# One-hots shared with ScalarE, four gate products and three pooling products moved, in a one-layer decoder step

## The diff under test

1. Of the first part's 16 gate products of the S5 branch, four (`ZA_IN_S5`) are computed among the state-space units of the sample tokens, and their sigmoids are kept in `outT[0]` until the mixer uses them.
2. Of the second part's eight pooling-input products, the last three are taken out of the loop over the selection heads and computed behind it, before the state space.
3. The plain one-hots are made by ScalarE as `relu(1 - 4 * |slot - lane|)`, in two kinds of passes (`Abs`, `Relu`), no longer by VectorE with `is_equal`; they have three buffers, not two. ScalarE's copies of a round are issued two rounds behind the one-hots.
4. VectorE takes three gathered steps for every four rounds, not two, so 16 more steps are done before the dense stretch; the last head's steps come in part between the softmax's request and its use.

```diff
+UB_IN_HEADS = 5
+ZA_IN_S5 = 4
-HOT, SLOT_ROWS = PH, PH + 2048
+HOT, SLOT_ROWS = (PH, PH + 1024, PH + 2816), PH + 2048
-AFTER_HOTS = AFTER_LATE + 32
+AFTER_HOTS = AFTER_LATE + 48
 def after_hot(b):
-    return AFTER_LATE + 2 * b + 2
+    return AFTER_LATE + 3 * b + 3
...
# TensorE, s5(0), sample tokens
                     for unit in range(NB):
                         if unit == 1:
                             s5_in(2, NS)
+                        main16(hT[0])
                         s5_out(unit, NS)
# TensorE, mixer
-                for m in range(8):
+                for i in range(8):
+                    rest = p == 0 and 2 * i >= ZA_IN_S5
+                    if rest:
+                        main16(hT[p])
                     if p == 0:
-                        main16(hT[p])
                         ada()
+                    if rest:
                         main16(hT[p])
                     main8(yaT[p])
# TensorE, heads
                 scores(hd, 0, 0, acc.n - 1)
+                if hd < UB_IN_HEADS:
+                    main16(hT[1])
+                    scores(hd, 1, 0, acc.n - 1)
+                else:
+                    scores(hd, 1, 0, acc.n)
+            for m in range(UB_IN_HEADS, KW):
                 main16(hT[1])
-                scores(hd, 1, 0, acc.n - 1)
             s5(1)
# TensorE, one-hots
                 pe.wait_ge(s["onehot_ready"], q + 1)
+                pe.wait_ge(s["plain_ready"], q + 1)
# ScalarE
             s5(0)
+            for m in range(ZA_IN_S5):
+                read(outT[0][:, m, :], ACT.Sigmoid)
             mixer(0)
...
+            act.wait_ge(s["slot_rows_in"], 1)
+            for q in range(TP // 4):
+                if q >= 3:
+                    act.wait_ge(s["g_made"], q - 2)
+                plain = hot[q % 3][0]
+                for j in range(4):
+                    n = 4 * q + j
+                    own.did(fn(plain[:, j, :], lane, ACT.Abs, scale=-1.0, bias=slot_rows[:, 1, n:n + 1]))
+                if q >= 2:
+                    gates_out(q - 2)
+                own.settle()
+                fn(plain, plain, ACT.Relu, scale=-4.0, bias=lane[:, 1:2]).then_inc(s["plain_ready"], 1)
+            for q in range(TP // 4 - 2, TP // 4):
+                gates_out(q)
# VectorE
             for hd in range(HEADS):
                 head(hd, 1)
-                steps(AFTER_OUT + 5 * hd + 5)
+                if hd < HEADS - 1:
+                    steps(AFTER_OUT + 5 * hd + 5)
...
             dve.sem_inc(s["late_ready"], 1)
+            steps(AFTER_LATE - 4)
             dve.wait_ge(s["late_exp"], 1)
...
             dve.sem_inc(s["slots_laid"], 1)
+            steps(AFTER_LATE)
...
             for q in range(TP // 4):
-                if q >= 2:
-                    dve.wait_ge(s["g_made"], q - 1)
-                did(tt(hot[q % 2][0], bc(lane, 1, 4), bc(slot_rows[:, 1, 4 * q:4 * q + 4], 2, 128), ALU.is_equal))
+                if q >= 3:
+                    dve.wait_ge(s["g_made"], q - 2)
                 for j in range(4):
                     n = 4 * q + j
-                    did(ts(hot[q % 2][1][:, j, :], lane, slot_rows[:, 0, n:n + 1], slot_rows[:, 2, n:n + 1],
+                    did(ts(hot[q % 3][1][:, j, :], lane, slot_rows[:, 0, n:n + 1], slot_rows[:, 2, n:n + 1],
                            ALU.is_equal, ALU.mult))
                 settle()
                 dve.sem_inc(s["onehot_ready"], 1)
                 if q % 4 == 3:
                     steps(after_hot(q // 4))
```

More of the change, by code:

```diff
@@ L117 @@
 onehot_ready g_made g_read h_read gate_done sum_read dense_done buf_used act_ready gelu_ready acc_ready fin_in
-fin_sum fin_row fin_out rows_made fold_read block_made block_read za_in""".split()
+fin_sum fin_row fin_out rows_made fold_read block_made block_read za_in slot_rows_in plain_ready""".split()
 class Count:
@@ L325, in layer @@
         own_sum = V(OWN_SUM, D)
-        hot = [(V3(HOT + 1024 * j, 4, 128), V3(HOT + 1024 * j + 512, 4, 128)) for j in range(2)]
+        hot = [(V3(at, 4, 128), V3(at + 512, 4, 128)) for at in HOT]
         slot_rows = V3(SLOT_ROWS, 3, TP)
@@ L411, in _ @@
                         whole(w_q, 2 * hd + 1)
-                        whole(w_in, KW + hd)
+                        if hd < UB_IN_HEADS:
+                            whole(w_in, KW + hd)
+                    for m in range(UB_IN_HEADS, KW):
+                        whole(w_in, KW + m)
                 for m in range(KD):
@@ L417, in _ @@
                     if p == 1:
+                        whole(w_in, KD + m)
+                if p == 0:
+                    for m in range(ZA_IN_S5):
                         whole(w_in, KD + m)
@@ L436, in _ @@
                 for i in range(8):
+                    rest = p == 0 and 2 * i >= ZA_IN_S5
+                    if rest:
+                        whole(w_in, KD + 2 * i)
                     if p == 0:
-                        whole(w_in, KD + 2 * i)
                         whole(w_ada, SC2 + 8 + i)
+                    if rest:
                         whole(w_in, KD + 2 * i + 1)
@@ L941, in one_hots @@
                 for i in range(4):
-                    last = mm(GATE[q % 4][:, 128 * i:128 * i + 128], hot[q % 2][0][:, i, :], hot[q % 2][1][:, i, :],
+                    last = mm(GATE[q % 4][:, 128 * i:128 * i + 128], hot[q % 3][0][:, i, :], hot[q % 3][1][:, i, :],
                               start=True, stop=True)
@@ L1123, in mixer @@
                 for i in range(8):
-                    if p == 0:
+                    rest = p == 0 and 2 * i >= ZA_IN_S5
+                    if rest:
                         if i > 1:
@@ L1173, in _ @@
                 query(1, 0, pairs.n)
-                read(ubT[1][:, hd, :], ACT.Copy)
+                if hd < UB_IN_HEADS:
+                    read(ubT[1][:, hd, :], ACT.Copy)
                 pairs.step(2)
+            fn(ustage, uaT[1][:, :, 0:L], ACT.Copy).then_inc(s["staged"], 1)
+            for m in range(UB_IN_HEADS, KW):
+                read(ubT[1][:, m, :], ACT.Copy)
             done("ub_ready")
-            fn(ustage, uaT[1][:, :, 0:L], ACT.Copy).then_inc(s["staged"], 1)
             s5(1)
@@ L1248, in _, with gates_out @@
             act.wait_ge(s["gt2_saved"], 32)
-            for b in range(16):
-                if b >= 2:
+            def gates_out(q):
+                b, i = q // 4, q % 4
+                if i == 0 and b >= 2:
                     act.wait_ge(g_stored[b % 2], 16 * (b // 2))
[L1252 to L1261, removed]
+                if q % 6 == 0:
+                    hidden(PER + 2 + q // 6)
+                act.wait_ge(s["g_made"], q + 1)
+                fn(gate_stage[b % 2].rearrange("p (c t j) -> p t c j", c=16, t=16)[:, 4 * i:4 * i + 4],
+                   GATE[q % 4].rearrange("p (t c j) -> p t c j", t=4, c=16), ACT.Copy).then_inc(s["g_read"], 1)
+                if i == 3:
+                    act.wait_ge(s["g_read"], 4 * b + 4)
+                    act.dma_start(gates[:, :, 16 * b:16 * b + 16, :].rearrange("c p t j -> p c (t j)"),
+                                  gate_stage[b % 2].rearrange("p (c w) -> p c w", c=16)).then_inc(g_stored[b % 2], 16)
+            act.wait_ge(s["slot_rows_in"], 1)
[12 more added lines that the diff above has]
+                gates_out(q)
             for m in range(PER + 13, 2 * PER):
@@ L1787, in mixer @@
                 for i in range(8):
-                    if p == 0:
+                    rest = p == 0 and 2 * i >= ZA_IN_S5
+                    if rest:
                         acc.step(2)
                     for j in range(2):
-                        gated(2 * i + j, j, sig(p, 2 * (i % 2) + j) if p == 0 else za_gate(2 * i + j))
+                        m = 2 * i + j
+                        gated(m, j, za_gate(m) if p == 1 else sig(p, 2 * (i % 2) + j) if rest else outT[0][:, m, :])
                     if p == 1:
@@ L1803, in keys_columns @@
                 signal("keys_laid")
-            acc.n = 2 + KD + KD
+            acc.n = 2 + KD + KD + ZA_IN_S5
             mixer(0)
@@ L2003, in _ @@
             pf.did(cp(slot_rows[:, 2, :], Z[:, 0:256]))
-            settle()
-            pf.settle()
+            signal("slot_rows_in")
             for q in range(TP // 4):
-                if q >= 2:
-                    dve.wait_ge(s["g_made"], q - 1)
-                did(tt(hot[q % 2][0], bc(lane, 1, 4), bc(slot_rows[:, 1, 4 * q:4 * q + 4], 2, 128), ALU.is_equal))
+                if q >= 3:
+                    dve.wait_ge(s["g_made"], q - 2)
                 for j in range(4):
                     n = 4 * q + j
-                    did(ts(hot[q % 2][1][:, j, :], lane, slot_rows[:, 0, n:n + 1], slot_rows[:, 2, n:n + 1],
+                    did(ts(hot[q % 3][1][:, j, :], lane, slot_rows[:, 0, n:n + 1], slot_rows[:, 2, n:n + 1],
                            ALU.is_equal, ALU.mult))
```

## The program it belongs to

```python
h = rmsnorm(x, g1) * (1 + sc1) + sh1            # sh1, sc1, gt1, ... = silu(c) @ w_ada + b_ada
u_a, u_b, z_ga, z_gb = split(h @ w_in)          # 1024, 1024, 2048, 2048 columns
y_a = s5_state_space(u_a)                       # diagonal recurrence over time, GELU, GLU
y_b = causal_pooling(u_b)                       # windows 2, 4, 8, 16, then a linear map per group
merged = sigmoid(z_ga) * (y_a @ p_a) + sigmoid(z_gb) * (y_b @ p_b)
x += gt1 * (merged @ w_out)
h2 = rmsnorm(x, g2) * (1 + sc2) + sh2
# per token and head (8 heads): top 16 of 128 keys in each half, top 16 of the 256 pairs
expert, gate = top16(h2 @ w_q, keys)            # expert = 128 * first key + second key
x += gt2 * sum(gate * gelu(h2 . peer_u[expert]) * peer_v[expert])   # 128 experts per token
out = rmsnorm(x, g_final)
```

## The kernel as it stood

| | before |
|---|---|
| median of 3 runs | 4015.51 us (4012.32 to 4016.28) |
| profiled execution, its span | 4009.65 us, 4007.9 us |
| TensorE busy | 3695.4 us (92%) |
| VectorE busy | 2499.8 us (62%) |
| ScalarE busy | 301.7 us (8%) |
| moved by DMA | 1256.80 MB, mean 314 GB/s |
| chain that ended last | DMA 35%, TensorE 34%, VectorE 25%, issue 5% |

### Profiler output for the unedited kernel

One profiled execution on the slowest core, in us unless ns is written; L12 is line 12 of the kernel. 1 busy time (PEld: TensorE's weight loads), 2 busy tenths in 40 slices (PEclk: granted clock), 3 DMA queues, 4 the chain that ended last, 5 costly groups with the idle time before them and its releaser, 6 DMA issues.

```text
span 4007.9 us, 50946 instructions
## 1 busy us (share of the span) xinstructions
PE 3695.4 (92%) x21387; PEld 3119.8 (78%) x21387; DVE 2499.8 (62%) x4074; ACT 301.7 (8%) x767; POOL 748.7 (19%) x627
## 2 busy tenths in 40 slices
PE   6899799999997999999986789999999999999998
PEld 4677577777786888887875678888888888888887
DVE  3319930012389998776888857666666666666665
ACT  1010010011000001101001200000000000000000
POOL 1000000000000222232322223222223222222220
PEclk7899899999998999999998899999999999999999
DMA  9565345465354678997886989999999999999996
GB/s 329 213 250 190 138 151 189 168 253 210 128 197 147 256 279 331 420 378 289 322 325 242 309 314 421 421 421 421 421 419 417 421 421 393 421 421 421 421 401 252
DMA packets 207212, 1256.80 MB, mean 314 GB/s; under 512 B 20183, under 2 KB 56015, under 8 KB 56694
## 3 DMA queue, kind: packets, MB, share of 16 engines
q1 hardware_dynamic: 84631, 611.24, 39.4%
q0 software_dynamic: 85360, 613.98, 37.7%
q10 hardware_dynamic: 36992, 28.31, 2.2%
HBM read 1225.96 MB, written 27.85 MB: 313 GB/s over the span
## 4 chain that ended last, share of the span: by engine, by line
DMA 35%; PE 34%; DVE 25%; issue 5%; POOL 1%; ACT 0%; DVEq 0%; SPq 0%; ACTq 0%; POOLq 0%
DMA arena<-peer_v,arena 21%; PE banks L616 20%; DMA arena<-peer_u,arena 11%; PE banks L913 9%; DVE arena L1333 4%; DVE arena L1343 3%; PE banks L639 2%; PE banks L598 1%; DVE arena L1631 1%; DMA arena<-w_ada 1%; DVE arena L2012 1%; PE banks L942 1%; DMA arena<-x_rows 1%; DVE arena L1863 1%; DVE arena L1856 1%
## 5 line engine op out<-in xcount | busy, mean ns | idle before, releaser
L913 PE MATMUL banks<-arena 128*128 128x256 f32 x8192 | 1801.7, 382 | 65.3 <-DVE arena L2036 37.0
L913 PEld LDWEIGHTS banks<-arena 128*128 128x128 f32 x8192 | 1567.5, 192 | 291.8 <-issue 75.4
L616 PE MATMUL banks<-arena 128*128 128x256 f32 (+1 forms) x6432 | 1518.5, 396 | 14.0 <-DMA arena<-w_out 4.5
L616 PEld LDWEIGHTS banks<-arena 128*128 128x128 f32 x6432 | 1218.2, 191 | 277.0 <-issue 16.9
L1343 DVE SCALAR_TENSOR_TENSOR arena<-arena 128x2048 f32<-128x2048 f32 x285 | 670.1, 2351 | 386.7 <-DMA arena<-peer_v,arena 385.5
L1333 DVE SCALAR_TENSOR_TENSOR arena<-arena 128x2048 f32<-128x2048 f32 x288 | 654.0, 2292 | 170.1 <-DMA arena<-peer_u,arena 163.4
L546 POOL DMA_INDIRECT arena<-peer_u,arena x288 | 416.5, 1446 | 1837.0 <-DVE arena L1333 1167.1
L546 POOL DMA_INDIRECT arena<-peer_v,arena x288 | 307.0, 1066 | 838.9 <-DVE arena L1343 754.1
L1209 ACT ACTIVATE arena<-banks 128x256 f32<-128x256 f32 x128 | 48.8, 384 | 1421.6 <-PE banks L913 1421.6
L1007 ACT ACTIVATE arena<-banks 128x288 f32<-128x288 f32 (+1 forms) x160 | 63.7, 398 | 991.0 <-PE banks L616 952.4
L598 PE MATMUL banks<-arena 128*128 128x128 f32 (+4 forms) x413 | 73.9, 314 | 69.4 <-DVEq L2000 28.8
(11 more groups left out here) (275 smaller groups left out, 1605.7 us busy)
## 6 DMA issues: line engine op xcount, KB each, us to landing
arena<-peer_ut SPq DMA_DIRECT2D x128, 1024.0 KB, 9.3
arena<-peer_vd SPq DMA_DIRECT2D x128, 1024.0 KB, 9.1
arena<-w_ada SPq DMA_DIRECT2D x96, 1024.0 KB, 7.2
arena<-w_in SPq DMA_DIRECT2D x96, 1024.0 KB, 4.9
arena<-w_out SPq DMA_DIRECT2D x32, 1024.0 KB, 9.0
arena<-peer_wq SPq DMA_DIRECT2D x32, 1024.0 KB, 4.9
arena<-w_proj_b SPq DMA_DIRECT2D x16, 1024.0 KB, 6.7
arena<-w_proj_a SPq DMA_DIRECT2D x16, 1024.0 KB, 7.9
```

Source lines behind the costliest of these rows:

```text
L616: last = mm(out, w, src[:, b, :], start=k == 0, stop=k == len(blocks) - 1)
L913: last = mm(dense_out(m), slab16[j][:, k, :], rows[:, k, :], start=k == 0, stop=k == KD - 1)
```

## Timing with the edit

Change in run time: -1.3%.

The changed kernel takes 3964.38 us (median of 4 runs, 3955.38 to 3967.69) against 4015.9 us before (4 runs, 4012.32 to 4017.49): a ratio of 0.9869, 95% interval 0.9851 to 0.9888. The profiled execution took 3967.69 us, the longest of the four; that of before took 4009.65 us. So the two traces differ by 42 us, the medians by 51.5 us, and the traces account for the 42.

A forecast was written before the change was run, and what follows sets the result against it. Three stages, different limits: VectorE in the first state space, VectorE's one-hots and steps, then full DMA engines beside near-saturated TensorE. 4015.5 - 22 - 25 = 3968 us, with 4 us for stalls 3972 us, range 3948 to 3998.

The forecast's parts named there:

- The gate products, 32 us moved, 10 handed back, 22 gained: First part's state space: four gate products of 8.03 us fill TensorE's idle gaps; last output 10 us later; net about 22 us gained.
- The pooling-input products, 0: Loop over the heads: three products leave a chain on VectorE for a TensorE gap before the second state space; counted 0.
- The stretch behind the one-hots, 25 of 40 us let through: Behind the one-hots: 16 rows fewer take 40 us from full DMA engines; nearly saturated TensorE lets about 25 us through.
- The one-hot stage keeps its length, 4 us for stalls: One-hot stage: stays at 199 us, DMA share rising from 0.83 to nearly 1; stalls between three engines priced at 4 us.
- Taking the plain ones away pays for 16 more gathered rows: One-hot stage: VectorE's 44.3 us of plain one-hots removed cover 16 more gathered rows of 2.29 us (37 us).
- The rival, ScalarE as the pace of the rounds at 4.1 us each: One-hot stage: ScalarE's copies wait for dense products; stage 262 us, 63 more, kernel near 4030 us; chance of slower 0.05.

## Looking back

### Why the prediction was right, and where two terms were not

The kernel takes 51.5 us less by the medians, and the main cause is twofold. Four gate products moved into waits of TensorE are worth 21 us: with all 16 back in the mixer the kernel took 3985.77 us, not 3964.38. Sixteen gathered rows of 1 MB, moved out of a stretch whose DMA engines are full into the one-hot stage, are worth 20 us net: with the rows put back behind it the kernel took 3983.84 us. The two remaining parts of the change gained nothing. The traces, 42 us apart, give these two and -2 us from the order around the last softmax, against +2.7 us by which the profiled run was already late before the change acts. The other 10 us of the medians are not shown by a trace. The profiled run of the changed kernel was the slowest of its four, and it reached the output products of the first part at 802.5 us, where five other kernels with the same code up to there came to them at 791.8 to 799.5 us; so part of the 10 us may lie there.

- *The gate products, 32 us moved, 10 handed back, 22 gained.* Right: 21.4 us by the run that undid it. The last state-space output did come 10.6 us later, because the last three products, of 8.03 us and more, overfill their gaps of 1.47, 6.39 and 6.47 us.
- *The pooling-input products, 0.* Right. With the three back in the loop over the heads the kernel took 3957.26 us (3953.03 to 3960.72) against 3955.38 to 3967.69. The loop's chain runs on VectorE; the move exchanged a wait of TensorE of 14.7 us for three products and smaller waits.
- *The stretch behind the one-hots, 25 of 40 us let through.* Mis-sized: it took 40.4 us less, all of the 40. The step that failed is the discount: that TensorE, which had no idle time in part of that stretch and was 95% busy in the rest, would let only 25 us of the 40 through. From 2780 to 3800 us TensorE was busy 974 of 1020 us, and 95% sounds like a limit; but the other 46 us are more than the 40 that the transfers could give. In the changed kernel it is busy 1000 of 1020. That the bytes do it, and not 16 steps fewer on VectorE, is shown: when 16 gathers in that stretch loaded 8 KB in place of 1 MB and VectorE did all its steps, the stretch fell from 1675.0 to 1634.9 us. The full DMA engines moved 418 to 421 GB/s at a share of 1.01. The Trainium skill, "Perfetto Trace Analysis", section "Roofline", says that a single active core is bounded by its 16 DMA engines at about 435 GB/s; the trace agrees, a few per cent below it.
- *The one-hot stage keeps its length, 4 us for stalls.* Mis-sized the other way: 216.3 us after 198.9, so +17.4. The step that failed is "Taking the plain ones away pays for 16 more gathered rows", a sum over VectorE's time. It pays nothing: with the plain one-hots on VectorE again, and still 16 rows more, the stage took 216.7 us and the kernel 3961.07 us (3958.93 to 3964.8). VectorE was busy 173 of 217 us with ScalarE's help and 206 of 217 without it. Without it VectorE sets the pace: 51 of the 64 rounds start on TensorE right behind VectorE's last one-hot. With it ScalarE does: 35 start right behind ScalarE's last pass, four behind VectorE. That the two paces give the same length is luck, as far as the runs show. The 16 rows cost about 20 us there: with two gathered rows for every four rounds, as before the change, and ScalarE still helping, the stage took 196.5 us. With 16 gathers in the stage cut to 8 KB, and VectorE doing all its steps, it took 211.7 us, so taking the bytes away alone gave back under 5 of the 20; how the rest splits between the steps and the waits stays open.
- *The rival, ScalarE as the pace of the rounds at 4.1 us each.* Its mechanism is what the trace shows, its price is not: ScalarE became the pace of the rounds, and its instructions, in order, wait for the dense products (28.2 us in all) and for stores of the gates (28.8 us) before they go on to the next one-hots. But a round took 2.26 us where ScalarE did not wait and 3.4 us over the stage (216.3 us for 64), so the stage grew by 17 us, not by 63.

The two misjudged terms, 15 us more behind and 13 us more in the one-hot stage, nearly cancel. The time came out 8 us below the forecast, and that sum says less for its terms than it seems to.

### What to carry to other kernels

Where the DMA engines were full, a megabyte cost its transfer time (here 2.5 us), and where they are not it may cost less; moving transfers forward into a stage with a lower share paid the difference, 20 us here for 16 MB. An engine that is 95% busy beside full DMA engines is no reason to discount such a gain before the idle 5% has been multiplied out. And giving an engine less work in a stage of short rounds gained nothing here, because the engine that took the work over became the pace: put the work back, keep the schedule, and time it, and look in the trace which engine's last instruction each round starts behind.

### What the runs showed of the hardware

- A ScalarE pass over 128 columns with a per-partition bias took 0.390 us, not the 0.31 us of a pass without one from which I had priced it; four back to back took 1.26 us, 512 columns with a bias 0.716 us. The Trainium skill, "ScalarE: Activation LUTs", section "What ACT_TABLE_LOAD costs", gives about 280 ns and 0.833 ns an element for a pass with a pointer bias, by which I estimate 387 and 706 ns here, and an overlap of about 93 ns between passes; the trace agrees with all three. `Abs`, `Relu` and `Copy` alternated in every round, and `Gelu` came in every sixth, with one table load (1.28 us, ahead of the first `Gelu`) and none in the rest of the one-hot stage.
- TensorE's granted clock fell from 0.90 to 0.81 in the one-hot stage, though TensorE was busy longer there (164.54 us, 147.18 before). Eight one-hot matmuls took 1.13 us at 2308.84 us, where the granted clock was 0.97, and 2.04 to 2.05 us from 2311.66 to 2318 us, where it was 0.50, the lower of its two levels (1.2 in place of 2.4 GHz), after TensorE had stood 0.45 and 1.68 us for one-hots. With the plain one-hots on VectorE the clock was 0.89 and the busy time 149.82 us, and the stage was as long. The number of matmuls was the same in each (834 to 837): part of what looked like more work of TensorE was the same work at a lower clock.
